# Pooling moved behind the input product, and row sums of squares from a second, token-major load of x

## The diff under test

The pooling is linear along the tokens, so it is taken behind the u product. That product now has the weights (128 channels) as stationary operand and the 144 local tokens of the transposed x moving, in two matmuls for each channel block: the high weights against the high and low x side by side (288 columns), and the low weights against the high x (144 columns). It comes out channel-major, so the turns are gone; per group of 256 channels ScalarE and VectorE evict it, VectorE applies the norm's factor, the window sums (1 to 4 steps), the ramp and the subtraction, and splits the result for "lin". The local copy of x is gone. For the sums of squares all of x is loaded a second time, token-major, in 8 blocks of 512 KB through 4 buffers; one ScalarE activation a block squares it and sums along the row. The squares from the transposed x, VectorE's sums and TensorE's products with ones are gone. ORDER is rewritten throughout.

```diff
 PIECES = {"v": 8, "v0": 4, "k": 4, "q": 8, "z": 8, "zp": 8, "op": 8, "g": 8, "u": 4, "lin": 2, "pe": 2,
-          "qt": 1, "zt": 1, "pt": 1, "ut": 1, "ht": 1}
-TURNS = ("qt", "zt", "pt", "ut", "ht")
-USES_X = ("v0", "v", "k", "q", "z", "zp")
+          "qt": 1, "zt": 1, "pt": 1, "ht": 1}
+TURNS = ("qt", "zt", "pt", "ht")
+USES_X = ("v0", "v", "k", "q", "z", "zp", "u")
...
-l1 s1 gload l0 xload0.0 xload0.1 xload0.2 l2 xload0.3 l3 s0 smalls xsplit0.0 l7 xload0.4 xload0.5 xload0.6 xsplit0.1
-l5 xload0.7 l10 l4 xload1.0 xload1.1 k0.0:0 l11 v0.0:0 v0.1:0 xsplit0.2 xsplit0.3 s3 v0.2:0 s2 l8 v0.3:0 v0.0:1
-v0.1:1 v0.2:1 v0.3:1 l9 v0.0:2 xsplit0.4 xsplit0.5 v0.1:2 xsplit0.6 xsplit0.7 v0.2:2 v0.3:2 v0.0:3 sums0 s4
-xsplit1.0 xload1.2 s5 rinv0 xload1.3 v0.1:3 l6 v0.2:3 v0.3:3 locload v0.0! v0.1! v0.2! s8 spread0 k0.0:1 k0.0:2
-k0.0:3 s10 xsplit1.1 xsplit1.2 k0.1:0 v0.4:0 xsplit1.3 xsplit1.4 k0.1:1 v0.5:0 v0.6:0 v0.7:0 xsplit1.5 v0.4:1 s11
-v0.3! v0.5:1 v0.6:1 v0.7:1 v0.4:2 sums1 k0.1:2 v0.5:2 xsplit1.6 xsplit1.7 v0.6:2 s6 v0.7:2 v0.4:3 s7 l12 s12 s9
-v0.5:3 v0.6:3 masks v0.7:3 k0.1:3 l14 rinv1 k0.0! v0.4! v0.5! v0.6! v0.7! spread1 q0.0:0 consts pool_norm window0
-f_act l13 pool0 window1 f_log q0.0:1 q0.0:2 pool_hi0 s13 q0.0:3 q0.0:4 q0.0:5 q0.0:6 l20 pool_lo0 s20 s14 l15 s15
-l16 s16 l19 l18 s18 q0.0:7 s19 l17 s17 pool1 f_sum l23 pool_lo1 f_turn u0.0:0 l21 window2 s23 u0.0:1 u0.0:2 l22
-u0.0:3 u0.0! s21 pool_hi1 s22 k0.1! pool2 l25 s25 l24 s24 u1.0:0 u1.0:1 l26 u1.0:2 s26 pool_hi2 l27 l29 u1.0:3 l28
-s27 window3 q1.0:0 q1.0:1 s28 s29 l30 u1.0! pool3 ut0.0:0 pool_lo2 q0.0! s30 cstore l31 s31 pool_hi3 q1.0:2 l37
-q1.0:3 l32 q1.0:4 s32 ut1.0:0 q1.0:5 pool_lo3 l35 s35 l33 s33 ut0.0! q1.0:6 q1.0:7 l34 s34 qt0.0:0 u2.0:0 u2.0:1
-ut1.0! l36 s36 qt0.0! s37 q1.0! l41 l42 u2.0:2 u2.0:3 u2.0! l38 s42 l39 s38 u3.0:0 u3.0:1 s39 u3.0:2 l43 scores0 s43
...
+xload0.0 gload l0 s0 l10 l2 xsplit0.0 xsplit0.1 xload0.1 l3 s3 l1 s1 xsplit0.2 xsplit0.3 xsplit0.4 xload0.2 s2
+xload0.3 xsplit0.5 xload0.4 xload0.5 xsplit0.6 xsplit0.7 l4 s4 xload0.6 xload0.7 xload1.0 square0 l5 s5 v0.0:0
+v0.1:0 v0.2:0 v0.3:0 tload0 tload1 s10 tload2 tload3 smalls k0.0:0 square1 l7 k0.0:1 k0.0:2 square2 xsplit1.0
+xsplit1.1 square3 rinv0 s7 v0.0:1 v0.1:1 v0.2:1 v0.3:1 v0.0:2 v0.1:2 xload1.1 l8 v0.2:2 v0.3:2 v0.0:3 v0.0! v0.1:3
+v0.1! k0.0:3 xload1.2 xload1.3 v0.2:3 l6 xsplit1.2 xsplit1.3 xsplit1.4 xsplit1.5 v0.3:3 v0.4:0 v0.5:0 v0.2! spread0
+xsplit1.6 v0.6:0 v0.7:0 v0.4:1 consts tload4 tload5 tload6 tload7 v0.5:1 v0.6:1 v0.7:1 xsplit1.7 v0.4:2 v0.5:2
+v0.6:2 v0.7:2 v0.4:3 square4 k0.0! s6 square5 square6 square7 s8 rinv1 k0.1:0 k0.1:1 v0.3! l9 s9 q0.0:0 v0.4! v0.5:3
+v0.5! v0.6:3 v0.6! v0.7:3 v0.7! l12 s12 halo l11 q0.0:1 spread1 l13 l14 k0.1:2 s13 s11 f_act k0.1:3 k0.1! s14 masks
+l15 s15 f_log q0.0:2 q0.0:3 q0.0:4 q0.0:5 q0.0:6 l19 s19 l18 s18 l17 s17 l16 s16 l20 s20 q0.0:7 l21 u0.0:0 u0.0:1
+u0.0:2 f_sum u0.0:3 s21 f_turn q0.0! u0.0! l22 u0.1:0 u0.1:1 u0.1:2 u0.1:3 u1.0:0 l24 s22 u0.1! u1.0:1 l25 u1.0:2
+s24 l23 u1.0:3 l27 unorm0 s23 s25 s27 slide0.0 l26 s26 u1.1:0 u1.1:1 pool0 u1.1:2 u1.1:3 q1.0:0 q1.0:1 q1.0:2 q1.0:3
+cstore l29 qt0.0:0 s29 l28 plsplit0 s28 l31 l30 s31 u1.0! s30 u1.1! l32 unorm1 s32 q1.0:4 q1.0:5 q1.0:6 q1.0:7
+slide1.0 q1.0! l34 s34 slide1.1 l33 s33 u2.0:0 u2.0:1 qt1.0:0 u2.0:2 pool1 u2.0:3 l35 s35 plsplit1 l37 s37 u2.0!
+u2.1:0 l42 u2.1:1 u2.1:2 u2.1:3 u2.1! l36 s36 l38 unorm2 l39 s38 lin0.0:0 slide2.0 slide2.1 slide2.2 s39 l44 pool2
+u3.0:0 u3.0:1 u3.0:2 l41 s42 s41 plsplit2 l40 s40 lin0.0:1 lin0.0! u3.0:3 u3.1:0 u3.0! u3.1:1 u3.1:2 u3.1:3 u3.1!
...
+    if kind == "u":
+        return (kind, 2 * i + j, piece // 2)
     if kind == "oa":
         return ("oa",) + piece
...
+                elif e[0] == "tload":
+                    b = e[1]
+                    if b >= TOK_BUFS:
+                        sp.wait_ge(squared, b - TOK_BUFS + 1)
+                    sp.dma_start(tok[:, b % TOK_BUFS], x_tok[b]).then_inc(tok_in[b % TOK_BUFS], 16)
...
-                elif e[0] == "locload":
-                    sp.dma_start(xn[:], x_loc).then_inc(loc_in, 16)
...
-                    sp.dma_start(x_own[:], x_res).then_inc(xown_in, 16)
+                    sp.dma_start(x_own[:], x_tok[OWN]).then_inc(xown_in, 16)
...
                 elif kind == "u":
-                    if n == 0:
-                        pe.wait_ge(pooled_lo, i + 1)
-                    b_h, b_l = weights(m, GC)
-                    for kk in range(2):
-                        k = 2 * n + kk
-                        last = three(dst[:, 0:GC], pooled_h[i % 2][:, k], pooled_l[i % 2][:, k], b_h[:, kk], b_l[:, kk],
-                                     k == 0, k == KB - 1)
+                    a_h, a_l = weights(m, P)
+                    x_split(KB * XPARTS)
+                    for k in (2 * n, 2 * n + 1):
+                        pe.matmul(dst[:, 0:2 * LOC].rearrange("p (s t) -> p s t", t=LOC), a_h[:, k % 4], x_hl[:, :, k, S - LOC:S],
+                                  start=k == 0, stop=False)
+                        last = pe.matmul(dst[:, 0:LOC], a_l[:, k % 4], x_h[:, k, S - LOC:S], start=False, stop=k == KB - 1)
                 elif kind == "lin":
-                    freed(pe, ("ut", 2 * i + n, 0))
+                    pe.wait_ge(pl_lo, 2 * i + n + 1)
...
-                    if kind == "ut":
-                        freed(pe, ("u", i, 0))
-                        blocks = [up[:, i % 2, c * P:(c + 1) * P] for c in range(2)]
...
-                elif e[0] == "sums":
+                elif e[0] == "spread":
 
                     j = e[1]
-                    pe.wait_ge(sq_added, (KB - 1) * (j + 1))
+                    pe.wait_ge(diag_done, j + 1)
                     if j:
                         pe.wait_ge(rinvb_done, j)
-                    for b in range(4 * j, 4 * j + 4):
-                        last = pe.matmul(pv[:, 0, b:b + 1], sq_sum[:, b * P:(b + 1) * P], ones[:, 0:1], start=True, stop=True)
-                    last.then_inc(sums_done, 1)
-                elif e[0] == "spread":
-
-                    j = e[1]
-                    pe.wait_ge(diag_done, j + 1)
                     pe.matmul(pv[:].rearrange("p s c -> p (s c)"), ones[:],
                               diag[:, 4 * j:4 * j + 4].rearrange("p b t -> p (b t)"), start=True, stop=True)\
                       .then_inc(spread_done, 1)
...
                 elif kind == "u":
-                    if i >= 2:
-                        done(act, ("ut", i - 2, 0))
-                    copy(up[:, i % 2], ps[:, 0:GC]).then_inc(free, 1)
-                elif kind == "ut":
-                    copy(plT_h[:, 2 * i:2 * i + 2], blocks[:, 0:2]).then_inc(pl_hi, 1)
+                    if i:
+                        act.wait_ge(pl_lo, i)
+                    copy(uy[:, j], ps[:, LOC:2 * LOC]).then_inc(u_low, 1)
                 elif kind == "lin":
-                    done(act, ("u", GROUPS - 1, 0))
...
                     act.activation(x_h[:, k, half(j)], x_raw[:, k, half(j)], ACT.Copy, scale=gpre[:, k:k + 1]).then_inc(x_hi, 1)
-                    n = KB * j + k
-                    if n >= 4:
-                        act.wait_ge(sq_added, adds(n - 4))
-                    act.activation(sq[:, n % 4], x_raw[:, k, half(j)], ACT.Square).then_inc(x_squared, 1)
+                elif e[0] == "square":
+                    b = e[1]
+                    act.wait_ge(tok_in[b % TOK_BUFS], 16 * (b // TOK_BUFS + 1))
+                    act.activation(tok[:, b % TOK_BUFS], tok[:, b % TOK_BUFS], ACT.Square, accum_out=ssq[:, b:b + 1])\
+                       .then_inc(squared, 1)
                 elif e[0] == "rinv":
                     j = e[1]
-                    act.wait_ge(sums_done, j + 1)
-                    act.activation(rms[:, 4 * j:4 * j + 4], pv[:, 0, 4 * j:4 * j + 4], ACT.Sqrt, bias=eps_sb[:], scale=1.0 / D)\
+                    act.wait_ge(squared, 4 * (j + 1))
+                    act.activation(rms[:, 4 * j:4 * j + 4], ssq[:, 4 * j:4 * j + 4], ACT.Sqrt, bias=eps_sb[:], scale=1.0 / D)\
                        .then_inc(rms_done, 1)
...
+                elif e[0] == "plsplit":
                     g = e[1]
-                    act.wait_ge(pooled_f, g + 1)
-                    if g >= 2:
-                        done(act, ("u", g - 2, 0))
-                    copy(pooled_h[g % 2][:], pooled_raw[g % 2][:]).then_inc(pooled_hi, 1)
+                    act.wait_ge(pooled, g + 1)
+                    if g == 0:
+                        act.wait_ge(f_scan, 1)
+                    copy(plT_h[:, 2 * g:2 * g + 2], uy[:, :, PAD:]).then_inc(pl_hi, 1)
...
-                elif kind == "ut":
-                    dve.wait_ge(pl_hi, UT_ORDER[unit] + 1)
-                    dve.wait_ge(f_scan, 1)
-                    dve.tensor_tensor(plT_l[:, 2 * i:2 * i + 2], blocks[:, 0:2], f32(plT_h[:, 2 * i:2 * i + 2]), ALU.subtract)\
-                       .then_inc(free, 1)
+                elif kind == "u":
```

(163 more changed lines are left out.)

83 lines of the change are left out of this document (16 added, 67 removed).

## What the kernel has to compute

```
hn   = rms_norm(x, norm_pre)                   # x: 1024 tokens x 1024
q, k, v, z_attn, f_logit, u_pool, z_pool = split(hn @ w_in)
log_f = log_sigmoid(f_logit + b_f)
attn = forgetting_attention(q, k, v, log_f) * silu(z_attn)      # 16 heads x 64
# multi_scale_pool: 4 groups of 256 channels, windows 2/4/8/16
for g, w in enumerate(POOL_WINDOWS):
    pooled[g] = trailing_mean(u[g], w) - u[g]  # fewer tokens at the start of the sequence
    mixed[g]  = pooled[g] @ w_pool[g]
pool = mixed * pool_scale * silu(z_pool)
h    = x + rms_norm(concat(attn, pool) @ w_out, norm_post)
out  = h + sigmoid(h @ w_pg) * (p @ w_pe)
```

## Baseline

| | |
|---|---|
| time, median of 3 runs | 390.75 us (388.92 to 392.45) |
| the profiled execution: its time, span of its slowest core | 387.21 us, 385.4 us |
| TensorE matmul busy | 352.3 us (91%) |
| VectorE busy | 261.7 us (68%) |
| ScalarE busy | 215.2 us (56%) |
| HBM read | 54.58 MB, 143 GB/s over the span |
| spans of the 8 cores | 370.8 to 385.4 us |
| mean granted TensorE clock, cores 0 to 3 and 4 to 7 | 0.903 and 0.967 |

### Profiler output for the unedited kernel

How to read it: one execution, slowest core, us unless ns; L and a number is a source line. 1 busy time by engine, 2 the same in 40 slices (tenths; PEclk the granted TensorE clock), 3 DMA queues, 4 the chain that set the end, 5 groups by cost and what they waited for, 6 DMA issues and landing times.

```text
span 385.4 us, 5414 instructions; the slowest of 8 cores (370.8 to 385.4 us)
## 1 busy us (share of the span) xinstructions
PE 352.3 (91%) x2020; PEld 308.9 (80%) x2020; DVE 261.7 (68%) x454; ACT 215.2 (56%) x395; POOL 0.2 (0%) x4
## 2 busy tenths in 40 slices
PE   4999997378899999999999999999999998779976
PEld 4988986357788899988889998888998886567755
DVE  2788779989867652174754537666246896898895
ACT  5769347358866551244544426554244656787892
POOL 0000000000000000000000000000000000000000
PEclk9988888678888888888999999999999999989999
DMA  6991008377665610510882132351422546999931
GB/s 182 301 313 56 29 23 237 107 195 220 162 195 145 185 55 2 138 27 3 207 224 59 55 85 80 101 145 56 138 89 76 191 138 153 302 299 323 292 119 55
DMA packets 28425, 55.51 MB, mean 144 GB/s; under 512 B 3648, under 2 KB 4288, under 8 KB 28400
## 3 DMA queue, kind: packets, MB, share of 16 engines
q1 hardware_dynamic: 28400, 55.18, 49.4%
HBM read 54.58 MB, written 0.59 MB: 143 GB/s over the span
## 4 chain that ended last, share of the span: by engine, by line
PE 70%; DMA 11%; DVE 11%; SPq 3%; ACT 2%; issue 2%; DVEq 0%
PE pj L632 18%; PE pj L633 18%; PE pj L634 18%; DMA w_raw<-w 7%; DVE w_l L1094 5%; PE pv L837 3%; PE tp L643 3%; DMA cb<-c_scratch 3%; PE sc L812 2%; PE sc L813 2%; DMA x_raw<-xq 2%; ACT w_h L844 1%; PE sc L634 1%; PE sc L632 1%; PE sc L633 1%
## 5 line engine op out<-in xcount | busy, mean ns | idle before, releaser
L1094 DVE TENSOR_TENSOR w_l<-w_raw,w_h 128x512 fp32r<-128x512 f32 (+1 forms) x152 | 98.1, 687 | 35.5 <-ACT w_h L844 35.0
L844 ACT ACTIVATE w_h<-w_raw 128x512 fp32r<-128x512 f32 (+1 forms) x152 | 88.5, 625 | 39.7 <-DMA w_raw<-w 39.0
L632 PE MATMUL pj<-w_h,x_h 128*128 128x256 f32 (+2 forms) x248 | 77.8, 314 | 1.4 <-DVE w_l L1094 1.4
L634 PE MATMUL pj<-w_h,x_l 128*128 128x256 f32 (+2 forms) x248 | 76.0, 306 | 0.0
L633 PE MATMUL pj<-w_l,x_h 128*128 128x256 f32 (+2 forms) x248 | 75.9, 306 | 0.0
L632 PE MATMUL pj<-x_h,w_h 128*128 128x512 f32 x128 | 54.3, 425 | 4.0 <-DVE x_l L1104 3.9
L632 PEld LDWEIGHTS pj<-w_h,x_h 128*128 128x128 f32 x248 | 50.2, 203 | 3.5 <-DVE w_l L1094 2.1
L634 PE MATMUL pj<-x_h,w_l 128*128 128x512 f32 x128 | 52.7, 411 | 0.0
L633 PE MATMUL pj<-x_l,w_h 128*128 128x512 f32 x128 | 52.6, 411 | 0.0
L633 PEld LDWEIGHTS pj<-w_l,x_h 128*128 128x128 f32 x248 | 50.1, 202 | 1.4
L634 PEld LDWEIGHTS pj<-w_h,x_l 128*128 128x128 f32 x248 | 50.0, 201 | 1.3
(11 more groups left out here) (201 smaller groups left out, 573.6 us busy)
## 6 DMA issues: line engine op xcount, KB each, us to landing
w_raw<-w SPq DMA_DIRECT2D x148, 256.0 KB, 4.4
cb<-c_scratch SPq DMA_DIRECT2D x16, 512.0 KB, 4.7
x_raw<-xq SPq DMA_DIRECT2D x8, 256.0 KB, 6.8
x_raw<-xq SPq DMA_DIRECT2D x4, 512.0 KB, 10.8
w_raw<-w SPq DMA_DIRECT2D x4, 272.0 KB, 7.0
xn<-x_loc SPq DMA_DIRECT2D x1, 576.0 KB, 13.2
gpost_b<-g_post SPq DMA_DIRECT2D x1, 512.0 KB, 6.3
x_own<-x_own SPq DMA_DIRECT2D x1, 512.0 KB, 8.5
```

Source lines behind the costliest of these rows:

```text
L632: pe.matmul(dst, a_h, b_h, start=start, stop=False)
L634: return pe.matmul(dst, a_l, b_h, start=False, stop=stop)
L844: return act.activation(dst, src, ACT.Copy, scale=scale)
L1094: dve.tensor_tensor(slot_at(w_l, m), slot_at(w_raw, m), f32(slot_at(w_h, m)), ALU.subtract).then_inc(w_lo, 1)
```

## Expected

The prediction took TensorE to bound the kernel nearly everywhere, but VectorE to bound 60 to 100 us. 390.75 - 8 (stretch) - 1 (TensorE) + 2.5 (loads) = 384, put at 386 us for doubt; range 379 to 395.

## On the chip

The kernel now needs 7.1% less time.

| | kernel before | kernel after |
|---|---|---|
| first comparison: median of 4 | 390.93 us | 370.14 us (362.28 to 378.87), ratio 0.929 (95%: 0.9095 to 0.9484) |
| repeated: median of 13 and of 4 | 378.23 us | 365.57 us (363.62 to 368.3), ratio 0.967 (95%: 0.9581 to 0.9759) |
| profiled execution of the repeat: span | 376.2 us | 363.0 us |
| TensorE matmul busy, idle | 338.4, 37.8 us | 337.3, 25.7 us |
| VectorE busy | 261.9 us | 245.5 us |

The change makes the kernel faster. In some executions one die is granted a lower TensorE clock and ends later: in the first comparison that holds, by its times, for the kernel before throughout (388.9 to 392.5 us; its profiled execution shows 0.903 on cores 0 to 3) and for two of the four executions of the kernel after (376.7 and 378.9 us, beside 363.6 and 362.3), and the ratios leave such executions out where others remain.

The account below looks back on a forecast made before the run.

Parts of the forecast that it names:

- the base of the sum: Whole kernel: 390.75 us, taken as the time of the kernel before, from which the gains and costs were reckoned.
- the price of the second load: First 30 us: 4 MB more loaded, 7 us of transfer ahead of half of x, mostly hidden: plus 2 to 3 us.
- the allowance: New u product: 2 us added to the sum of 384 for doubt about fp32r matmuls narrower than 256 columns.
- the TensorE work: Whole kernel: u product from 12.5 to 14.1 us, about 3 us saved on turns and column sums; net minus 1.
- 8 us for the stretch: 60 to 100 us: some 9 us less VectorE work brings the stretch from 40 us to 31 or 33: minus 8.
- The adds of the x phase: x phase: 14 VectorE adds of 0.69 us, 9.6 us, removed; no separate gain in the sum.
- the rival at 395 us: New u product: 144-column matmuls at plain f32 rate, 14 us more TensorE, about 395 us; slower by over 1% given 0.17.
- The term for the product: u product on TensorE: 96 matmuls of 0.13 us, 12.5 us, become 64 pairs, 14.1 us, priced by columns.
- The turns and the column sums: TensorE: work removed by the change, claimed to save about 3 us.

## Afterwards

### Why the prediction was wrong

The forecast was 386 us, range 379 to 395, by a sum of 390.75 - 8 - 1 + 2.5 and an allowance of 2. Measured were 370.1 us, and 365.6 when the comparison was repeated. The direction and the main mechanism held. What failed is the base of the sum, 12.5 us too high, and then the price of the second load, the allowance, and the TensorE work, which was priced by columns and without its clock.

**The main cause.** At equal clock the change takes the kernel from 378.2 to 365.6 us. Of these 12.7 us, some 8 are VectorE work taken out of the pooling, whose operations there fell from 21.0 to 13.0 us: with the window sums made three times (9.0 us more) and 14 adds put back among the splits of x, so that VectorE is as busy as before (262.0 us), the kernel took 374.9 us, and with the adds alone 366.4 us, a difference of 8.6 us. VectorE is over nine tenths busy from 60 to 100 us, and TensorE waits there for the weight splits that stand behind the pooling. The forecast said this: 8 us for the stretch. TensorE's idle time did fall by 7.3 us there and by 1.4 us more up to 160 us. But only about half of what the window sums cost is idle time (26.1 to 30.3 us, medians over the cores); the other half is TensorE's busy time (333.6 to 338.5 us), since it runs part of the stretch at the lower clock again.

**The base.** The sum began at 390.75 us, the median given for the kernel before. Its profile had one die at a low granted clock: it shows 0.903 on cores 0 to 3 and 0.967 on cores 4 to 7, whose spans are 374.0 us in the median against 382.6. Run again, the kernel before took 378.1 us. The windows from 100 to 160 us of that first profile show the same stretch at both clocks (core 0, then core 4):

```profile
100.00:160.00 60.00, 60.00 (x362) 54.94 (x361) 33.55 (x59) 29.89 (x56) 0.00 (x0) 0.81 0.46 124
100.00:160.00 60.00, 58.25 (x381) 52.37 (x380) 35.20 (x64) 30.62 (x56) 0.00 (x0) 1.00 0.47 120
```

The two clocks stood in the profile, and the forecast did not use them. From 378.2 us the same sum gives 371.7 us, and 373.7 with the allowance, which is 8 us above the 365.6 us measured, in place of 20.

**The second load of x: +2.5 us in the sum, nothing measured.** TensorE is idle for 7.3 us in the first 60 us after the change and was for 8.0 us before, while the DMA share from 20 to 60 us rises from 0.43 to 0.81. The load is hidden, but by the rewritten order and not by itself. In the order of before the same load, with the sums by ScalarE, made the kernel 2.1% slower in either of two placements (385.5 and 387.0 us), with one wait of 9.1 us for a weight split behind the squares, or of 9.8 us for the norm's factor. The forecast had 7 us of transfer ahead of half of x, which the measured rate bears out (2.1 MB at about 300 GB/s, an estimate), and left open which work would cover it; the list of the change showed it, with fifteen pieces of the v and k products between the fourth square and the step that spreads the factor, where the old order has three.

The Trainium skill, page "TensorE: Matmul & The Clock Gate", section "Architectural detail: the array is 16× 32×32, not 1× 128×128", says "ACT/DVE are strict FIFO". The trace of the first of these two kernels agrees: the weights had been asked for ahead of the tokens, and ScalarE's split of them still began at 29.2 us, right after the fourth square.

**The adds of the x phase: nothing in the sum, nothing measured.** Putting them back cost 0.8 us (366.4 against 365.6 us). A theory of mine on the way, that they delayed all that follows, fell with that run. What taking the norm part back as a whole costs in the new order, 7 us (372.0 us), is TensorE's: on core 1 it has 5.0 us more busy time, in which are the column sums (2.8 us there) and ten microseconds at a clock of 0.66 where it is 1.00 otherwise, and 3.9 us more idle time, 3.5 of them from 60 to 100 us. How much of it an order made for the sums would win back was not tried.

**The narrow matmul: +2 us of allowance, and the rival at 395 us.** The forecast allowed for matmuls of 144 fp32r columns that go at the rate of plain f32. The timeline of the kernel after shows that they don't go so slowly (core 1):

```profile
76.46 0.34 PE L718 MATMUL pj<-x_hl,w_h 128*128 128x288 f32 x1
76.64 0.23 PE L720 MATMUL pj<-x_hl,w_l 128*128 128x144 f32 x1
76.70 0.34 PE L718 MATMUL pj<-x_hl,w_h 128*128 128x288 f32 x1
76.88 0.23 PE L720 MATMUL pj<-x_hl,w_l 128*128 128x144 f32 x1
76.95 0.34 PE L718 MATMUL pj<-x_hl,w_h 128*128 128x288 f32 x1
```

The next matmul starts 0.06 us after one of 144 columns: a rate of one column a cycle, not a quarter of it. But a pair takes 0.247 us, so 64 pairs take 15.8 us; the old u product had one matmul every 0.12 us at the same clock, 96 of them 11.5 us. The term for the product was therefore +4.3 us and not the +1.6 us forecast. The forecast had scaled both products by their columns from 512 columns every 0.26 us, which is the rate of the die at 0.81 (0.23 us at full clock), and the short matmuls take more than their columns. The turns and the column sums that fell away took 1.6 and 1.9 us, where the forecast had about 3, so TensorE's work grew by 0.8 us at one clock and did not shrink by 1.

**What the sum had not at all: the clock in the stretch, and the end.** After the wait for the low part of the first pooled x (pooled_l), the kernel before runs its first u product at half clock (core 5):

```profile
71.40 0.55 PE L632 MATMUL pj<-w_h,pooled_h 128*128 128x256 f32 x1 [5.10 <-DVE pooled_l L1167]
71.76 0.42 PE L633 MATMUL pj<-w_l,pooled_h 128*128 128x256 f32 x1
71.97 0.41 PE L634 MATMUL pj<-w_h,pooled_l 128*128 128x256 f32 x1
...
86.83 0.28 PE L633 MATMUL sc<-w_l,pooled_h 128*128 128x256 f32 x1
86.94 0.28 PE L634 MATMUL sc<-w_h,pooled_l 128*128 128x256 f32 x1
```

One starts every 0.213 us there against 0.12 us at 87 us, 2.2 us lost over 24 matmuls. The mean clock from 60 to 100 us was 0.88; it is 1.00 after the change, and 0.87 again with the window sums tripled. This pays for the dearer u product and more: TensorE's busy time ends at 337.3 us against 338.4 on the slowest cores, and at 335.0 against 338.1 in the median over the cores. Behind 300 us another 2.3 us of idle time are gone (1.7 in the median over the cores, which differ by about 3 us among themselves); why was not tested. The 3.3 us that divide the kernel with VectorE's work put back from the kernel before are idle time: TensorE is as busy there as before (338.5 and 338.1 us) and idles 30.3 us against 34.3. Whether the new order or the place of the pooling behind its product saves them was not separated.

### What to carry to other kernels

Price a piece of work on a side engine by the stretch it stands in: 9.0 us of VectorE operations cost 8.6 us where the engine was over nine tenths busy and TensorE waited for its weight splits, and 9.6 us of them cost 0.8 us in the stretch before. Count in what TensorE's clock loses behind such waits: it was about half of the 8.6 us. Before taking a median as the base of a sum, look at the granted clock of each core, and reckon from the cores that had the full clock. An added load is hidden or not by what stands between it and the step that needs it in each engine's own order, so a part of a change that comes with a new order must be judged in that order: with the same 4 MB and the row sums made from them the kernel was 7 to 9 us slower in the old one.
